# Forming the next input in place on VectorE and transposing it in two parts, instead of folding it into diagonal matmuls

## What was changed

VectorE now adds rstd * `y_joint` to `xn` in place, a quarter at a time (`mix`), and TensorE transposes the finished quarters. Quarters 0 and 1 are transposed before the first weight unit of the next stage, quarters 2 and 3 behind it (in the third boundary behind the first half of the router's matmuls). The diagonal matrices, the matmuls against them, the opening rank-one matmuls and the identity matmuls of the fold go; so do, in the third boundary, ScalarE's scaled copies and GpSimd's adds that formed the token-major input for the experts. The order of VectorE's residual updates around the evictions changes too.

```diff
--- before.py
+++ after.py
@@ -112,7 +96,6 @@
         bnst = sb("bnst", [P, NT, 6], F32)
         bnag = sb("bnag", [P, NT, 2], F32)
         lg = sb("lg", [P, NT, NE], F32)
-        diag = sb("diag", [P, NT, P], F32)
         rank = sb("rank", [P, NT, NE], F32)
         mask = sb("mask", [P, NT, NE], F32)
         gate = sb("gate", [P, NT, NE], F32)
@@ -165,8 +148,7 @@
         post_ok = sem("post_ok")
         fourth_out = sem("fourth_out")
         fourth_ok = sem("fourth_ok")
-        diag_ok = sem("diag_ok")
-        y_normed = sem("y_normed")
+        mixed = sem("mixed")
         xn_ready = sem("xn_ready")
         rstd_ok = sem("rstd_ok")
         out_ps = sem("out_ps")
@@ -237,7 +219,6 @@
 
 
         Z = (4, 0)
-        TOKEN_ORDER = (0, 2, 1, 3)
 
         def quarter(tensor, q):
             return tensor[:, q % 2, (q // 2) * CW:(q // 2 + 1) * CW]
@@ -337,12 +318,6 @@
                         vector(gain_pre[:, :], ln_gb[1:2, :], pre_loaded)
                     pool.wait_ge(post_ok, 3 * (k + 1))
                     vector(gain_post[:, :], gains[2 * k + 3:2 * k + 4, :], post_loaded)
-
-            pool.wait_ge(hT_ps, 4 * 6)
-            for i, q in enumerate(TOKEN_ORDER):
-                pool.wait_ge(y_normed, i + 1)
-                nc.gpsimd.tensor_tensor(quarter(xn, q), quarter(xn, q), zbuf[:, q // 2, q % 2, :], ALU.add)\
-                    .then_inc(xn_ready, 1)
 
             pool.wait_ge(x_ready, 4 * 3)
             nc.gpsimd.memset(acc, 0.0).then_inc(acc_ok, 1)
@@ -539,13 +514,6 @@
             nc.scalar.activation(rw_hi[:, :, :], rw[:, :, :], ACT.Copy).then_inc(rw_h, 1)
             mixer(1)
 
-            act.wait_ge(diag_ok, NT * 3)
-            act.wait_ge(joint_ok, 3 * 3)
-            for q in TOKEN_ORDER:
-                if q == 3:
-                    act.wait_ge(fourth_ok, 2 * 2 + 1)
-                nc.scalar.activation(zbuf[:, q // 2, q % 2, :], quarter(y_joint, q), ACT.Copy,
-                                     scale=rstd[:, 1, q % 2:q % 2 + 1]).then_inc(y_normed, 1)
             evict_hT(5, 4)
             squares_of_x(6)
             hi(MOE_AT + 2)
@@ -553,7 +521,7 @@
             nc.scalar.activation(lgT[:, :], bank[4][0:NE, 0:SEQ], ACT.Copy).then_inc(lgT_ok, 1)
             act.wait_ge(rstd_ok, 4)
             for t in range(NT):
-                act.wait_ge(xn_ready, 4 + 2 * (t + 1))
+                act.wait_ge(mixed, 4 * 2 + 3 + t)
                 nc.scalar.activation(xg_hi[:, t, :], xn[:, t, :], ACT.Copy, scale=rstd[:, 0, t:t + 1]).then_inc(xg_h, 1)
             act.wait_ge(shifted, 1)
             nc.scalar.activation(gate[:, :, :], lg[:, :, :], ACT.Exp).then_inc(exp_ok, 1)
@@ -662,29 +630,30 @@
                         dve.wait_ge(fourth_ok, 2 * (k + 1))
                     residual(y_post, q)
 
+                def mix(q):
+                    if q == 0:
+                        dve.wait_ge(joint_ok, 3 * (k + 1))
+                    if q == 3:
+                        dve.wait_ge(fourth_ok, 2 * k + 1)
+                    nc.vector.scalar_tensor_tensor(quarter(xn, q), quarter(y_joint, q), rstd[:, 1, q % 2:q % 2 + 1],
+                                                   quarter(xn, q), ALU.mult, ALU.add).then_inc(mixed, 1)
+
                 rms(n, rstd[:, 1, :])
-                for t in range(NT):
-                    nc.vector.tensor_scalar(diag[:, t, :], ident, rstd[:, 1, t:t + 1], None, ALU.mult)\
-                        .then_inc(diag_ok, 1)
-                for q in range(posted, 3):
-                    times_post(n, q, old)
-
-                urgent = n == 5
-                if urgent:
-                    take(0)
-                    take(1)
+                mix(0)
+                mix(1)
+                if posted < 1:
+                    times_post(n, 0, old)
                 evict_hT(m, new, 0)
                 evict_hT(m, new, 1)
-                if urgent:
-                    take(2)
-                    take(3)
-                else:
-                    take(0)
+                mix(2)
+                mix(3)
+                for q in range(max(posted, 1), 3):
+                    times_post(n, q, old)
+                take(0)
                 evict_hT(m, new, 2)
                 evict_hT(m, new, 3)
-                if not urgent:
-                    for q in range(1, 4):
-                        take(q)
+                for q in range(1, 4):
+                    take(q)
                 if ahead is not None:
                     lo(ahead)
                 rms(n + 1, rstd[:, 0, :])
@@ -985,28 +954,11 @@
                     last = nc.tensor.transpose(bank[base + q][:, k * P:(k + 1) * P], tensor[:, q % 2, c0:c0 + P], ident)
                 last.then_inc(hT_ps, 1)
 
-            def next_hT(k, base):
-
-
-                pe.wait_ge(id_ok, 1)
-                pe.wait_ge(xn_begun, 3 * k + 2)
-                for q in range(4):
-                    nc.tensor.matmul(bank[base + q][:, :], ident_r[0:1, :], ident_r[0:1, 1:2].broadcast_to([1, CW]),
-                                     start=True, stop=False)
-                    for i in range(4):
-                        c0 = (q // 2) * CW + i * P
-                        nc.tensor.matmul(bank[base + q][:, i * P:(i + 1) * P], xn[:, q % 2, c0:c0 + P], ident,
-                                         start=False, stop=False)
-                pe.wait_ge(diag_ok, NT * (k + 1))
-                pe.wait_ge(joint_ok, 3 * (k + 1))
-                for q in range(4):
-                    if q == 3:
-                        pe.wait_ge(fourth_ok, 2 * k + 1)
-                    for i in range(4):
-                        c0 = (q // 2) * CW + i * P
-                        last = nc.tensor.matmul(bank[base + q][:, i * P:(i + 1) * P], y_joint[:, q % 2, c0:c0 + P],
-                                                diag[:, q % 2, :], start=False, stop=i == 3)
-                    last.then_inc(hT_ps, 1)
+            def next_hT(k, base, half):
+
+                for q in range(2 * half, 2 * half + 2):
+                    pe.wait_ge(mixed, 4 * k + q + 1)
+                    transposed(xn, base, q)
 
             def keep_warm(spare, count):
 
@@ -1030,6 +982,8 @@
                         pe.wait_ge(lo_ready, u + 1)
                         for t in range(NT):
                             if c == 0:
+                                if l and h and t == 0:
+                                    next_hT(1, 0, 1)
 
                                 pe.wait_ge(hT_lo_ok, 4 * (3 * l) + 2 * h + t + 1)
                             for i in range(4):
@@ -1268,6 +1222,8 @@
                 pe.wait_ge(rw_l, 1)
                 dst = bank[4][0:NE, 0:SEQ]
                 for k in range(KD):
+                    if k == 4:
+                        next_hT(2, 4, 1)
                     if k % 4 == 0:
                         pe.wait_ge(hT_lo_ok, 4 * 5 + k // 2 + 2)
                     for a, w in enumerate((rw_hi, rw_lo)):
@@ -1296,15 +1252,21 @@
                 pe.wait_ge(xn_ready, q + 1)
                 transposed(xn, Z[0], q)
             mixer(0)
-            next_hT(0, 0)
-
-            swiglu(DENSE_AT, DENSE_AT, 0, GD, 3, NT, lambda h, t: pe.wait_ge(hT_lo_ok, 4 * 2 + 2 * h + t + 1))
-            next_hT(1, 0)
+            next_hT(0, 0, 0)
+
+            def dense_input(h, t):
+                if h and t == 0:
+                    next_hT(0, 0, 1)
+                pe.wait_ge(hT_lo_ok, 4 * 2 + 2 * h + t + 1)
+
+            swiglu(DENSE_AT, DENSE_AT, 0, GD, 3, NT, dense_input)
+            next_hT(1, 0, 0)
             mixer(1)
-            next_hT(2, 4)
+            next_hT(2, 4, 0)
             route()
             keep_warm(bank[7], 11)
             pe.wait_ge(xg_l, NT)
+            pe.wait_ge(id_ok, 1)
             moe_round(0)
             pe.wait_ge(route_ok, 1)
             more = pe.value_load(again[0:1, 0:1], min_val=0, max_val=1)
```

## The computation

```python
for l in range(DEPTH):
    h = rms_norm(x, pre_mix_g[l])
    y = token_mixer(h, ...)            # w_in 1024 x 3584, Fourier and gMLP branches, w_out 1024 x 1024
    x = x + rms_norm(y, post_mix_g[l])
    h = rms_norm(x, pre_ffn_g[l])
    y = swiglu(h, w1, w3, w2) if l == 0 else moe_swiglu(h, ...)   # 2816 wide; 8 experts of 3584, top 2
    x = x + rms_norm(y, post_ffn_g[l])

def rms_norm(x, g):
    return x * lax.rsqrt(jnp.mean(x * x, axis=-1, keepdims=True) + RMS_EPS) * g
```

## The kernel as it stood

| | before |
|---|---|
| median of 3 runs | 1552.25 us (1550.29 to 1554.26) |
| profiled execution, its span | 1551.0 us |
| TensorE busy | 1505.7 us, 97% |
| VectorE busy | 1210.8 us, 78% |
| ScalarE busy | 975.0 us, 63% |
| GpSimd busy | 28.5 us, 2% |
| DMA | 285 GB/s on the mean |
| chain that ended last, by engine | PE 89%, DVE 3%, issue 3%, ACT 3%, DMA 1% |

### Profiler output for the unedited kernel

One profiled execution on the slowest core, in us unless ns is written; L12 is line 12 of the kernel. 1 busy time (PEld: TensorE's weight loads), 2 busy tenths in 40 slices (PEclk: granted clock), 3 DMA queues, 4 the chain that ended last, 5 costly groups with the idle time before them and its releaser, 6 DMA issues.

```text
span 1551.0 us, 20474 instructions
## 1 busy us (share of the span) xinstructions
PE 1505.7 (97%) x6994; PEld 1234.9 (80%) x6994; DVE 1210.8 (78%) x1064; ACT 975.0 (63%) x868; POOL 28.5 (2%) x34
## 2 busy tenths in 40 slices
PE   8999999999999899999999999999999999999996
PEld 7788888888788788788878878878877887887885
DVE  5557655566577798888879888979888888988987
ACT  5344544445344677677767767767767777776774
POOL 1000000000001100000000000000000000000001
PEclk9999999999999999999999999999999999999999
DMA  9545555544444399789979979979988997997992
GB/s 375 196 172 173 177 185 184 194 179 169 165 179 160 120 374 375 298 353 377 362 275 373 375 281 375 371 291 362 374 347 308 374 374 280 371 375 291 373 377 98
DMA packets 62354, 442.40 MB, mean 285 GB/s; under 512 B 7008, under 2 KB 7008, under 8 KB 9456
## 3 DMA queue, kind: packets, MB, share of 16 engines
q1 hardware_dynamic: 60624, 436.14, 73.7%
q0 software_dynamic: 1696, 5.81, 1.1%
HBM read 440.87 MB, written 1.05 MB: 285 GB/s over the span
## 4 chain that ended last, share of the span: by engine, by line
PE 89%; DVE 3%; issue 3%; ACT 3%; DMA 1%; DVEq 0%; ACTq 0%; SPq 0%
PE bank L977 28%; PE bank L979 27%; PE bank L978 27%; PE bank L1161 2%; ACT w_hi L368 2%; DVE w_lo L588 1%; PE bank L1057 1%; PE bank L998 1%; PE bank L1007 1%; DMA x_res<-x 1%; ACT L470 1%; DVE gates L863 0%; DVE hT_lo L838 0%; PE bank L985 0%; PE bank L1067 0%
## 5 line engine op out<-in xcount | busy, mean ns | idle before, releaser
L588 DVE TENSOR_TENSOR w_lo<-raw,w_hi 128x2048 fp32r<-128x2048 f32 x413 | 945.7, 2291 | 259.8 <-ACT w_hi L368 251.0
L368 ACT ACTIVATE w_hi<-raw 128x2048 fp32r<-128x2048 f32 x413 | 789.7, 1914 | 176.8 <-PE bank L979 172.2
L977 PE MATMUL bank<-w_hi,hT_hi 128*128 128x512 f32 x1360 | 545.1, 401 | 15.3 <-DVE gates L863 12.1
L979 PE MATMUL bank<-w_hi,hT_lo 128*128 128x512 f32 x1360 | 531.8, 391 | 0.0
L978 PE MATMUL bank<-w_lo,hT_hi 128*128 128x512 f32 x1360 | 530.9, 390 | 0.0
L977 PEld LDWEIGHTS bank<-w_hi,hT_hi 128*128 128x128 f32 x1360 | 255.9, 188 | 70.7 <-issue 13.6
L979 PEld LDWEIGHTS bank<-w_hi,hT_lo 128*128 128x128 f32 x1360 | 255.8, 188 | 54.8
L978 PEld LDWEIGHTS bank<-w_lo,hT_hi 128*128 128x128 f32 x1360 | 256.5, 189 | 49.7 <-issue 0.5
L977 PE MATMUL bank<-w_hi,gT_hi 128*128 128x512 f32 x536 | 209.9, 392 | 0.0
L979 PE MATMUL bank<-w_hi,gT_lo 128*128 128x512 f32 x536 | 208.8, 389 | 0.0
L978 PE MATMUL bank<-w_lo,gT_hi 128*128 128x512 f32 x536 | 208.6, 389 | 0.0
(11 more groups left out here) (151 smaller groups left out, 719.5 us busy)
## 6 DMA issues: line engine op xcount, KB each, us to landing
raw<-units_b SPq DMA_DIRECT2D x336, 1024.0 KB, 4.8
raw<-units_a SPq DMA_DIRECT2D x77, 1024.0 KB, 4.8
gain_pre<-gains POOLq DMA_DIRECT2D x4, 512.0 KB, 4.0
gain_post<-gains POOLq DMA_DIRECT2D x4, 512.0 KB, 4.4
x_res<-x SPq DMA_DIRECT2D x2, 512.0 KB, 9.3
gain_pre<-ln_gb POOLq DMA_DIRECT2D x2, 512.0 KB, 6.6
out<-x_res SPq DMA_DIRECT2D x4, 256.0 KB, 2.1
cst<-consts SPq DMA_DIRECT2D x1, 640.0 KB, 21.4
```

Source lines behind the costliest of these rows:

```text
L368: nc.scalar.activation(w_hi[:, like % SPLIT, :], raw[:, like % RAW, :], ACT.Copy).then_inc(hi_ready, 1)
L588: nc.vector.tensor_tensor(w_lo[:, like % SPLIT, :], raw[:, like % RAW, :], w_hi[:, like % SPLIT, :].bitcast(F32), ALU.subtract).then_inc(l ...
L977: nc.tensor.matmul(dst, xh, wh, start=start, stop=False)
L979: return nc.tensor.matmul(dst, xl, wh, start=False, stop=stop)
```

## Expected

The prediction took TensorE to bound the kernel at the first boundary, busy throughout with the fold. Its terms, 2 x 1.5 + 0.3 - 0.5 = +2.8 us, gave 1555.0 us, with a range of 1550.0 to 1560.0.

## Measured

New time over old: 1.0045, so close to no change.

| | before | after |
|---|---|---|
| median | 1552.97 us (1550.29 to 1555.28, 6 runs) | 1559.14 us (1558.01 to 1562.99, 6 runs) |
| span of the profiled execution | 1551.0 us | 1557.4 us |
| TensorE busy | 1505.7 us | 1491.1 us |

The change made the kernel slower: the ratio over the runs is 1.0045, with an interval of 1.0032 to 1.0057, and the two medians differ by 6.2 us, 0.40%. The busy time of TensorE fell by 14.6 us and the kernel still lost these 6.2 us. These are the head of the page of the kernel after and its rows on the clock and on what TensorE waited for. The rows of waits give engine, line, what was waited for, microseconds in total, times and the longest wait.

A forecast was written before the change was run, and what follows sets the result against it.

The forecast's parts named there:

- Within 0.3%: Whole kernel: the time stays within 0.3% of before; chance 0.67, against 0.08 for faster and 0.25 for slower.
- No gain from the earlier start, as the second half's wait takes it back: Boundaries one and two: first weight matmul 1.9 us earlier, second half's exposed transposes and evictions about 2.0 us; near zero each.
- 1.5 us lost to the clock at each of boundaries one and two: Some 5.4 us of TensorE idle time lowers the clock, partly over weight matmuls: 1.5 us lost at each boundary.
- 0.3 us for splits and squares that come later: Boundaries one and two: ScalarE and VectorE reach next splits and squares later, waiting for the second half; 0.3 us lost together.
- 0.5 us gained at the third boundary, by a shorter chain without GpSimd: Third boundary, bound by the router's chain: four GpSimd adds and four ScalarE scalings go, transposes are split; -0.5 us.

## Looking back

### Why the prediction came out as it did

The forecast was 1555.0 us, 2.8 us over before, in a range of 1550.0 to 1560.0; the change measured 1559.14 against 1552.97 us. The side and the main mechanism were right; the size forecast was less than half of the 6.2 us, and one term came out for another reason than the one given. "Within 0.3%" was called likeliest and the result lies beyond that bound, at 0.40% by the medians.

The main cause of the slowdown is the idle time of TensorE. The fold that the change removes was not work in the way of anything: it filled the 5.4 us in which VectorE computes the row scale. Without it the granted clock fell to the 1.2 GHz level, and the first transposes and a good part of the first weight unit ran at the low clock. Filling the gap with 20 unused matmuls (into a bank that nothing reads) at each of the three boundaries between the stages (warming, in what follows), and changing nothing else, brought the kernel from 1559.14 to 1554.33 us, 4.8 of the 6.2 us lost. In the profiled execution of that kernel, the fastest of ten, the clock was back at 1.00 at the first two boundaries; the other nine have no trace. The Trainium skill, "TensorE: Matmul & The Clock Gate", section "Part 1: The HAM clock gate (the "warmup" mystery)", says that the clock is set by how busy TensorE has been recently; the traces agree, with 0.50 behind 5.4 idle us at the first two boundaries and 1.00 where these were filled.

Step by step:

- **No gain from the earlier start, as the second half's wait takes it back.** Right. A start 1.9 us earlier was forecast; 1.31 us was measured, or 1.75 us once warming let the transposes run at full speed. For the second pair 2.0 us was forecast and 2.01 us measured, at both boundaries and with warming as without. At full clock the two nearly cancel, as forecast: some 0.25 us is lost at each boundary.
- **1.5 us lost to the clock at each of boundaries one and two.** The cause was right, and this is the most mis-sized term inside the boundaries. The unit alone lost 1.42 us at the first and 1.99 us at the second, and the transposes ahead of it, at 1.97 instead of 1.03 us, delayed the start by another 0.44 us. Warming gave back 1.88 and 2.46 us: 4.3 us for the two where 3.0 was forecast. The forecast priced only the weight matmuls, and the one row of a low clock that it had stood behind a shorter idle time, 2.94 us. With the same 5.39 us of idle time the low clock cost the two units differently, so its price is no fixed number.
- **0.3 us for splits and squares that come later.** The amount can be there, the reason is not. Start, slow unit and wait leave 0.14 and 0.13 us of the two boundaries over, but TensorE's matmuls waited no longer for the low parts of the weights than before, 3.3 against 3.2 us in the whole kernel.
- **0.5 us gained at the third boundary, by a shorter chain without GpSimd.** The number was close (0.43 us) by luck. VectorE's chain from the squares to the logits did become 3.15 us shorter (3.20 and not 6.35 us), but it started 4.29 us later, because the squares waited for the late second pair, so the router's counting matmuls came 1.14 us later. The net gain came from unused matmuls ahead of the gather, which ran at full clock in this execution, 2.70 us against 4.32 us. That GpSimd held VectorE up is read from the traces and was not tested alone: an instruction on two numbers per partition took 2.96 us beside GpSimd's adds and the fill that follows them (506.48 to 509.44), and 0.60 us in the kernel after, beside the fill alone; both times it ended within 0.03 us of the fill. The Trainium skill, "SBUF — State Buffer", section "Who interferes with whom", gives VectorE and GpSimd a shared port pair that one of them locks at a time; these durations agree with it.
- **Nothing in the expert stage.** The three boundaries make 4.64 us of the 6.4 us between the two spans. Some 1.6 us of the rest is one more long period among the expert loops, 129.2 instead of 127.6 us. The kernel before has such a period too; in each that was read the granted clock fell to 0.50 once. A link with the change was not shown, and how often it happens in the executions without a trace is not known.

A second cause was behind the first: the 2.01 us in which TensorE transposes the second pair and waits for its evictions. With that pair moved between the two token tiles of the first weight unit, in addition to the unused matmuls, the kernel took 1551.31 us; with all four quarters transposed ahead of the unit and the unused matmuls kept it took 1548.94 us, 4.0 us under the kernel before. So transposing in two parts around the first weight unit cost about 1.0 to 1.7 us at each of the first two boundaries, and the in-place mix is worth having here once the idle time is filled.

### What to carry to other kernels

Before work is taken off the engine that bounds a kernel, look at what its next instruction will then wait for: if that is another engine's chain, the removed work becomes idle time, and on TensorE idle time can cost a second time through the granted clock. Put filler matmuls into a free bank for the length of that wait, and measure both the transposes and the first matmuls behind it. Splitting a transposed input paid in no run here: with the second part right behind the first unit, its transposes and both evictions were exposed, and even with matmuls over the evictions the first boundary took 24.14 us against 23.74 us unsplit, both at full clock.

### What the runs showed of the hardware beyond what was expected

- The clock did not respond in one fixed way. At the third boundary all five kernels with the in-place mix wait 3.1 us ahead of the same 12 unused matmuls behind the router. These took 2.94 us in the changed kernel and with both edits (unused matmuls in the gap, second pair moved forward), 4.57 us with the unused matmuls alone, and 5.49 us with the second pair moved forward alone and with the split undone. At boundary two the clock dipped to 0.51 in the kernel with both edits and stayed at 1.00 in the one with the unused matmuls alone, though TensorE had done the same up to there. Each of these is one execution.
- Untouched code varies in a step of 1.6 us: an expert period is 127.6 or 129.2 us, and the long ones that were read hold one dip of the granted clock to 0.50. Over ten runs of the kernel with unused matmuls in the gap, the span went from 1549.1 us at a mean granted clock of 0.995 to 1556.4 us at 0.989. Its profiled execution was the fastest of the ten, so its boundary sum, 0.31 us below that of before, sits beside a median that is 1.4 us above. The same section of the Trainium skill's "TensorE: Matmul & The Clock Gate" says that the number of slow matmuls differs between runs of one kernel, and the spread of the ten runs' mean clocks agrees with it, though of nine of them no trace shows single matmuls.
